# Router sums on TensorE: the product of x and g as the moving operand, the mean square as one more column, and modulation turned by transposes

## Chip, cores, metric

One core of one Trainium2 chip. The metric is the device time of one execution in microseconds (us), the median of several runs. All data are float32, and every product on TensorE appears in the trace as two weight loads (PEld) and two passes (PE).

## The reference, cut to what matters

Two layers of a diffusion trunk serve 128 prompt tokens and 128 sample tokens (T = 256, D = 1024). A vector per request group gives six modulation vectors per layer (`adaln_params`: silu(c) times w_ada, plus b_ada). Each layer runs a mixer (even: SSD and attention, odd: gated linear attention), adds its output to x, and then runs a mixture of experts:

```python
def rms_norm(x, w):
    y = xf * lax.rsqrt(jnp.mean(xf * xf, axis=-1, keepdims=True) + EPS)
def modulate(x, norm_w, shift, scale):
    return rms_norm(x, norm_w) * (1 + scale) + shift
# hier_moe(h = modulate(...)):
g_logit = t @ w_rg + b_rg          # 4 groups
e_logit = t @ w_re + b_re          # 16 experts
```

The best group and its two best experts are chosen per token, and 16 experts (gate, up, down; 6 MB of weights each) are applied.

With g = (1 + scale) times the norm's weight, the logits are rstd times the sum over features of x, g and the router weight, plus the sum of shift and the router weight, plus a bias. So the sums over features can be made from x before the root mean square is known. Both kernels do that.

## The kernel before, in words

x is kept transposed: `xT` has features on the partitions, in KT = 8 tiles of 128, and 256 token columns. Weights come through 12 slots of 1 MB (six in `ring`, six in other buffers); the SP queue issues the loads in a fixed order, each when TensorE has released the slot (`slot_used`). The order of all work is written out by hand, one program for each engine, tied by semaphores.

**Modulation.** `ada(i)` (L514) multiplies a quarter-wide set of rows into PSUM bank 7, four column groups of the array side by side. After eight of them a copy goes to `asum`, and `ada_turn` (L524) turns it: four products of `asum` with `pick`, eight columns of the identity. `ada_mods` (L1541 to L1555, on VectorE) adds the bias. This happens six times. Some `ada(i)` are used as fillers (`fill`, L1028) between the steps of layer 0's router.

**End of a mixer.** `out(c)` (L603, L973) makes two feature tiles of the mixer's output at a time. VectorE adds them to x (L1787 in layer 0, L1928 in layer 1) and releases `x_ready`. For each tile k ScalarE then squares x into `hT` (L1213, `sq`), and POOL makes XG = x times g (L480, `xg`). TensorE runs `tail(k)`: tails 0 and 1 after the second `out`, 2 and 3 after the third, 4 to 7 after the last. `tail(k)` is `stat` (L541) and `raw_logits` (L550):

- `stat`: two products with `hT` as 128-wide weights and two moving columns give the mean square per token in bank 0;
- `raw_logits`: two products of `WRG` (router weights times g, made on VectorE by `router_weights`, L1579) with 128 token columns of x, and one of the plain router weights with the two columns of shift. They use column group k % 4, so the sums lie in four partial sums in bank 3.

**The router's start** (`moe`, L993 and `router_norm`, L1587). VectorE copies the partial sums to `PARTS2` (L1590). TensorE folds the four partial sums into tokens by logits (L996). VectorE makes `FOLDB` from the shift sums (L1592, L1593), and one product with ones (L998) spreads them over the tokens. ScalarE has meanwhile taken the root of the mean square (L1218), as soon as `stat` was done; VectorE takes the reciprocal (L1595) and forms the logits (L1599, L1601); TensorE spreads the reciprocal over the partitions (L1002). Then VectorE makes hT = XG times that (L1605), ScalarE and POOL add the shift, TensorE turns hT into tokens, and VectorE chooses the experts. In layer 0 fillers stand between these steps on TensorE: `ada(32)` ahead of the fold, `ada(33)` between the logits and the spread reciprocal.

**The experts.** Two experts a pass ("pair"), eight passes a layer.

Of the kernel before, what the change touches and what calls it, by code (L numbers as in the profile page):

```python
# [20 lines left out]
ALU = mybir.AluOpType  # L21
# [81 lines left out]
def build(nc, A, O):  # L103
    with ExitStack() as ctx:
# [41 lines left out]
        lr = sb("lr", [LOWRANK + 1, 2 * T])  # L146
        tiny = sb("tiny", [P, 1024])
        need = ctx.enter_context(nc.sbuf_tensor("need", [P, 2], mybir.dt.int32))
        pref = sb("pref", [P, 4])
# [33 lines left out]

        XG = W(4).rearrange("p (k t) -> p k t", k=KT)
        WRG = W(5)[:, 1024:1536].rearrange("p (s k n) -> p s k n", s=NS, k=KT)
        FOLDB = W(5)[:, 1536:1600]
        PARTS2 = rstd[:, 0:2, :].rearrange("p a t -> p (a t)")[:, 0:T + NS]
# [28 lines left out]
        asum = rstd[:, 2:4, :].rearrange("p a t -> p (a t)")  # L216
        pick = cst[:, IDENT, :].rearrange("p (j r) -> p j r", r=32)[:, :, 0:NS]

# [203 lines left out]
        def _(pool):  # L422
# [48 lines left out]
            for l in range(2):  # L471
                if l:
                    pool.wait_ge(S("gy_turned"), 4)
                    pool.wait_ge(S("mods"), 6)
                else:
                    pool.wait_ge(S("yss"), 1)
                    pool.wait_ge(S("mods"), 3)
                for k in range(KT):
                    pool.wait_ge(S("x_ready"), (2 * l + 1) * KT + k + 1)
                    pool.tensor_tensor(XG[:, k, :].rearrange("p (s t) -> p s t", s=NS), xT[:, k, :].rearrange("p (s t) -> p s t", s=NS),  # L480
                                       mods[:, l, 32 + k, :][:, :, None].broadcast_to([P, NS, P]), ALU.mult).then_inc(S("xg"), 1)
# [7 lines left out]
        def _(pe):  # L489
# [34 lines left out]
            def ada_turn(unit):  # L524

                pe.wait_ge(S("ada_copied"), unit + 1)
                for c in range(4):
                    last = mm(pe, ps[:, 7, 8 * c:8 * c + 8], asum[:, c * P:(c + 1) * P], pick, True, True)
                last.then_inc(S("ada_turned"), 1)
# [10 lines left out]

            def stat(l, k):  # L541

                i = 2 * l + 1
                pe.wait_ge(S("sq"), KT * i + k + 1)
                for s in range(NS):
                    last = mm(pe, ps[:, 0, 2 * s:2 * s + 2], hT[:, k, tk(s)], C(MEAN_D)[:, 0:2], k == 0 and s == 0, k == KT - 1, shared=True)
                if k == KT - 1:
                    last.then_inc(S("ss"), 1)

            def raw_logits(l, k):  # L550

                i, j = 2 * l + 1, k % 4
                if k == 0:
                    pe.wait_ge(S("wrg"), l + 1)
                    pe.wait_ge(S("mods"), 3 * l + 3)
                pe.wait_ge(S("x_ready"), KT * i + k + 1)
                for s in range(NS):
                    mm(pe, ps[32 * j:32 * j + 32, 3, tk(s)], WRG[:, s, k, :], xT[:, k, tk(s)], k < 4 and s == 0, k >= 4, shared=True)
                last = mm(pe, ps[32 * j:32 * j + 32, 3, T:T + NS], wr[:, l, k, :], mods[:, l, 24 + k, :], False, k >= 4, shared=True)
                if k == KT - 1:  # L560
                    last.then_inc(S("parts"), 1)
# [23 lines left out]
            def even():  # L585
# [258 lines left out]
                def tail(k):  # L844
                    stat(0, k)
                    raw_logits(0, k)

# [13 lines left out]
            def odd():  # L861
# [107 lines left out]
                def tail(k):  # L969
                    stat(1, k)  # L970
                    raw_logits(1, k)

# [14 lines left out]
            def moe(l):  # L987
# [7 lines left out]
                for s in range(NS):  # L995
                    mm(pe, ps[:, 4, 32 * s:32 * s + 32], PARTS2[:, tk(s)], fold[:, :], True, True)  # L996
                pe.wait_ge(S("fold_bias"), l + 1)
                mm(pe, ps[:, 4, 64:128], C(ONES), FOLDB, True, True).then_inc(S("logits"), 1)  # L998
                fill(33, 34)
# [188 lines left out]
        def _(act):  # L1188
# [19 lines left out]
            def norm(i):  # L1208
# [5 lines left out]
                act.wait_ge(S("set_up"), 1)  # L1214
                act.wait_ge(S("ss"), i + 1)
                if i % 2:
                    act.wait_ge(S("sqrt_table"), i)
                    act.activation(tiny[:, RMS:RMS + 4], ps[:, 0, 0:4], ACT.Sqrt, bias=eps[:, :]).then_inc(S("rms"), 1)  # L1218
                    for k in range(KT):
# [290 lines left out]
        def _(dve):  # L1510
# [9 lines left out]
            for i in range(4):  # L1520
                dve.memset(pref[:, i:i + 1], float(4 - i)).then_inc(S("set_up"), 1)
            dve.memset(lr[:, :], 1.0).then_inc(S("set_up"), 1)
            dve.wait_ge(S("ident_in"), 16)
            step(dve.tensor_reduce(fold[:, :], C(IDENT).rearrange("p (j c) -> p c j", j=4), AX.X, ALU.add))
# [21 lines left out]
            def ada_mods(i):  # L1546
# [3 lines left out]
                tt(mods[:, l, u:u + 16, :].rearrange("p (j c) s -> p j c s", j=4),  # L1550
                   ps[:, 7, 0:32].rearrange("p (c j s) -> p j c s", c=4, j=4),
                   feat[:, BADA + 48 * l + u:BADA + 48 * l + u + 16].rearrange("p (j c) -> p j c", j=4)[:, :, :, None].broadcast_to([P, 4, 4, NS]), ALU.add).then_inc(S("mods"), 1)
# [25 lines left out]

            def router_weights(l):  # L1579

                for s in range(NS):
                    last = tt(WRG[:, s], wr[:, l], mods[:, l, 32:40, s:s + 1].broadcast_to([P, KT, 32]), ALU.mult)
                    if s == 0:
                        step(last)
                last.then_inc(S("wrg"), 1)

            def router_norm(l):  # L1587
# [3 lines left out]
                dve.wait_ge(S("parts_copied"), 2 * l + 2)  # L1591
                step(ts(FOLDB[:, 0:32], fold[:, :], PARTS2[:, T:T + 1], None, ALU.mult))  # L1592
                ts(FOLDB[:, 32:64], fold[:, :], PARTS2[:, T + 1:T + 2], None, ALU.mult).then_inc(S("fold_bias"), 1)  # L1593
                dve.wait_ge(S("rms"), 2 * l + 2)
                dve.reciprocal(tiny[:, RTOK:RTOK + 4], tiny[:, RMS:RMS + 4]).then_inc(S("rstd_tok"), 1)  # L1595
                dve.wait_ge(S("rstd_tok"), l + 1)
                dve.wait_ge(S("logits"), l + 1)
                lb, lg = t2(LBR, 20), t2(LG, 20)
# [4 lines left out]
                for a in range(2):  # L1603
                    dve.wait_ge(S("xg"), 8 * l + 4 * a + 4)
                    tt(hT[:, 4 * a:4 * a + 4, :], XG[:, 4 * a:4 * a + 4, :], ps[:, 5, 0:T][:, None, :].broadcast_to([P, 4, T]), ALU.mult).then_inc(S("h_mult"), 1)  # L1605

# [28 lines left out]
            def even():  # L1635
# [184 lines left out]
                probs_out(5)  # L1820
                router_weights(0)
                dve.wait_ge(S("part_added"), 4)
# [7 lines left out]
            def odd():  # L1830
# [86 lines left out]
                scale_outputs(1)  # L1917
                dve.wait_ge(S("gy_raw"), 2)
                router_weights(1)
                gate_outputs(0, 1)  # L1920
# [170 lines left out]
```

## Time and profile before

| | us |
|---|---|
| median of 3 runs (lowest, highest) | 1022.99 (1022.9, 1025.6) |
| the profiled execution | 1023.33 |
| its span, first to last instruction | 1021.0 |
| TensorE busy in the span | 966.4 |
| VectorE, ScalarE, POOL busy | 269.1, 202.1, 49.4 |
| DMA | 302.88 MB, mean 297 GB/s |

The profile is one execution, so lengths are read from it and set against its own 1023.33 us; 2.33 us of that lie outside its span. Times in rows count from the span's start. A row "x8" is eight instructions merged; its length runs from the first one's start to the last one's end. Layer 0's tails and router lie between 300 and 336 us, layer 1's between 728 and 764 us.

### The profile page before, as it was taken

The page shows a single profiled execution, that of the slowest core. Times are in us where ns is not written, and L with a number is a line of the kernel's source. Part 1 is how long each engine was busy: PE and PEld are TensorE (multiplying, and loading weights), DVE is VectorE, ACT ScalarE, POOL GpSimd, SP SyncE. Part 2 cuts the span into 40 slices and gives each one's busy share as a digit, 9 for nine tenths or more (in the row PEclk, how much of TensorE's full clock was granted, in tenths as well). Part 3 has the DMA queues.
Part 4 walks back from the last instruction along what each step waited for, and adds up shares of the span by engine and source line. Part 5 has one row for each costly group of instructions (what it writes and reads, how often), then busy time and mean ns, then how long its engine had stood idle before and what let it go on. Part 6 is the DMA issues. An engine that isn't in the chain of part 4 may idle for free.

```text
span 1021.0 us, 12937 instructions
## 1 busy us (share of the span) xinstructions
PE 966.4 (95%) x5306; PEld 604.1 (59%) x5306; DVE 269.1 (26%) x552; ACT 202.1 (20%) x413; POOL 49.4 (5%) x55
## 2 busy tenths in 40 slices
PE   5899999999999999999999799999979999999995
PEld 3677757867787445555553378877875444555533
DVE  2456552253523300000000424224142000000004
ACT  2224332222312310000000324113031000000003
POOL 0601220000001000000000000000110000000000
PEclk9899999999999999999999999999979999999998
DMA  9997357486596999999999632442826999999961
GB/s 363 333 369 251 134 194 253 162 303 243 170 403 263 394 393 424 424 425 424 424 424 412 194 124 83 127 163 62 326 108 258 392 422 425 425 424 425 423 259 42
DMA packets 84740, 302.88 MB, mean 297 GB/s; under 512 B 5261, under 2 KB 53143, under 8 KB 53975
## 3 DMA queue, kind: packets, MB, share of 16 engines
q1 hardware_dynamic: 76880, 295.91, 73.8%
q10 hardware_dynamic: 7047, 5.49, 1.7%
q0 software_dynamic: 768, 0.83, 0.4%
q8 instruction: 34, 0.56, 0.2%
q14 instruction: 11, 0.09, 0.0%
HBM read 298.81 MB, written 3.41 MB: 296 GB/s over the span
## 4 chain that ended last, share of the span: by engine, by line
PE 89%; DMA 4%; DVE 3%; ACT 1%; issue 1%; SPq 1%; DVEq 0%; ACTq 0%
PE ps L319 87%; PE ps L494 2%; DMA ring<-in_w_in_even_dram 2%; DMA conv<-in_w_ada_dram 2%; DVE hT L1605 0%; SPq L337 0%; DVE rstd L1564 0%; DVE hT L1570 0%; DVE tiny L1938 0%; ACT wide L1475 0%; DVE wide L2019 0%; ACT wide L1334 0%; DVE xT L1611 0%; DVE xT L1787 0%; DVE wide L2011 0%
## 5 line engine op out<-in xcount | busy, mean ns | idle before, releaser
L319 PE MATMUL ps<-ring,wide 128*64 128x512 f32 x768 | 171.0, 594 | 1.5 <-ACT wide L1470 1.5
L319 PE MATMUL ps<-hT,ring 128*128 128x256 f32 x576 | 128.8, 381 | 0.5 <-DMA ring<-in_w_in_even_dram 0.5
L319 PEld LDWEIGHTS ps<-hT,ring 128*128 128x128 f32 x576 | 108.1, 190 | 21.0 <-issue 5.6
L319 PE MATMUL ps<-conv,wide 128*64 128x512 f32 (+1 forms) x400 | 116.8, 585 | 0.9 <-DVE wide L1974 0.9
L319 PEld LDWEIGHTS ps<-ring,wide 128*64 128x64 f32 x768 | 53.7, 137 | 107.1 <-issue 105.1
L319 PEld LDWEIGHTS ps<-conv,wide 128*64 128x64 f32 x400 | 37.6, 137 | 74.3 <-issue 71.9
L319 PE MATMUL ps<-wide 128*128 (+4 forms) x480 | 75.8, 332 | 1.6 <-DVE wide L2011 1.6
L2019 DVE TENSOR_TENSOR wide<-wide,ps 128x512 f32<-128x512 f32 x16 | 16.8, 1053 | 203.3 <-PE ps L319 203.3
L319 PEld LDWEIGHTS ps<-wide,xtok 128*128 128x128 f32 x512 | 60.2, 197 | 13.5 <-issue 9.7
L319 PEld LDWEIGHTS ps<-wide 128*128 128x128 f32 (+1 forms) x480 | 59.2, 165 | 13.6 <-issue 4.4
L319 PE MATMUL ps<-wide,xtok 128*128 (+1 forms) x512 | 63.2, 283 | 2.3 <-ACT wide L1475 1.5
L319 PE MATMUL ps<-yatt,ring 128*128 128x256 f32 x256 | 56.8, 381 | 1.7 <-DVE yatt L1911 1.7
L319 PE MATMUL ps<-ring,hT 128*128 128x256 f32 x256 | 58.0, 387 | 0.0
L319 PE MATMUL ps<-zs,wide 128*64 128x512 f32 x128 | 57.6, 593 | 0.0
L319 PE MATMUL ps<-yatt,wide 128*64 128x512 f32 x128 | 57.6, 593 | 0.0
L319 PE MATMUL ps<-qT,wide 128*64 128x512 f32 x128 | 57.5, 592 | 0.0
L319 PEld LDWEIGHTS ps<-ring,hT 128*128 128x128 f32 x256 | 49.3, 194 | 9.6 <-issue 2.0
L2011 DVE COPY wide<-ps 128x512 f32<-128x512 f32 x16 | 11.1, 692 | 160.9 <-PE ps L319 160.9
L319 PEld LDWEIGHTS ps<-yatt,ring 128*128 128x128 f32 x256 | 48.1, 190 | 8.4 <-issue 2.1
L319 PE MATMUL ps<-ring,csilu 128*32 128x512 f32 x352 | 45.9, 620 | 1.1 <-ACT csilu L1206 1.1
L1452 ACT ACTIVATE wide<-ps 128x512 f32<-128x512 f32 x16 | 9.6, 597 | 152.6 <-PE ps L319 152.6
L319 PEld LDWEIGHTS ps<-zs,wide 128*64 128x64 f32 x128 | 17.4, 137 | 35.7 <-issue 35.7
(278 smaller groups left out, 947.9 us busy)
## 6 DMA issues: line engine op xcount, KB each, us to landing
ring<-in_w_down_exp_dram SPq DMA_DIRECT2D x64, 1024.0 KB, 11.8
conv<-in_w_gate_exp_dram SPq DMA_DIRECT2D x48, 1024.0 KB, 12.9
ring<-in_w_ada_dram SPq DMA_DIRECT2D x44, 1024.0 KB, 8.0
ring<-in_w_up_exp_dram SPq DMA_DIRECT2D x32, 1024.0 KB, 17.1
qT<-in_w_gate_exp_dram SPq DMA_DIRECT2D x16, 1024.0 KB, 15.4
zs<-in_w_up_exp_dram SPq DMA_DIRECT2D x16, 1024.0 KB, 15.2
yatt<-in_w_up_exp_dram SPq DMA_DIRECT2D x16, 1024.0 KB, 16.6
ring<-in_w_in_even_dram SPq DMA_DIRECT2D x14, 1024.0 KB, 7.1
```

What stands on the lines that cost most here:

```text
L319: return pe.matmul(out, lhsT, rhs, start=first, stop=last, skip_group_check=shared)
L494: return pe.transpose(out, in_, cst[0:n, IDENT, 0:n])
L1452: act.activation(YS[:, 0:512], ps[:, 0, :], ACT.Copy).then_inc(S("ys"), 1)
L2011: dve.tensor_copy(YS[:, 512:1024], ps[:, 1, :]).then_inc(S("ys"), 1)
L2019: tt(rows_of(HACT), row_order(SIL), row_order(ps[:, 3, :]), ALU.mult).then_inc(S("hact"), 1)
```

## The change

`stat` and `raw_logits` become one function of two products for each tile: the plain router weights times XG, whose rows get two more columns that hold the shift, and `mean_row` times the squares. `mean_row` is zero but for column 20, which is 1/D. `router_weights`, `WRG` and `FOLDB` go. XG now has rows of 258.

```diff
+        mean_row = sb("mean_row", [P, 32])
...
-        XG = W(4).rearrange("p (k t) -> p k t", k=KT)
-        WRG = W(5)[:, 1024:1536].rearrange("p (s k n) -> p s k n", s=NS, k=KT)
-        FOLDB = W(5)[:, 1536:1600]
+        XG = wide[...][:, 4 * 2048:4 * 2048 + KT * (T + NS)].rearrange("p (k t) -> p k t", k=KT)
...
 # POOL, ahead of its products of a layer
+                    pool.wait_ge(S("aux_out"), len(AUX))    
+                pool.tensor_copy(XG[:, :, T:T + NS], mods[:, l, 24:24 + KT, :]).then_inc(S("xg_shift"), 1)
...
 # TensorE, ada_turn
-                    last = mm(pe, ps[:, 7, 8 * c:8 * c + 8], asum[:, c * P:(c + 1) * P], pick, True, True)
+                    last = turn(ps[:, 7, c * P:(c + 1) * P], asum[:, c * P:(c + 1) * P])
...
-            def stat(l, k): ...
-            def raw_logits(l, k): ...
+            def router_sums(l, k):
+                j = k % 4
+                rows = ps[32 * j:32 * j + 32, 3, 0:T + NS]
+                if k == 0:
+                    pe.wait_ge(S("xg_shift"), l + 1)
+                pe.wait_ge(S("xg"), KT * l + k + 1)
+                mm(pe, rows, wr[:, l, k, :], XG[:, k, :], k < 4, False, shared=True)
+                pe.wait_ge(S("sq"), KT * (2 * l + 1) + k + 1)
+                last = mm(pe, rows[:, 0:T], mean_row[:, :], hT[:, k, :], False, k >= 4, shared=True)
+                if k == KT - 1:
+                    last.then_inc(S("parts"), 1)
...
 # TensorE, moe: the spread shift sums
-                pe.wait_ge(S("fold_bias"), l + 1)
-                mm(pe, ps[:, 4, 64:128], C(ONES), FOLDB, True, True).then_inc(S("logits"), 1)
+                for s in range(NS):
+                    last = mm(pe, ps[:, 4, 64 + 32 * s:96 + 32 * s], PARTS2[:, T + s:T + s + 1].broadcast_to([P, P]), fold[:, :], True, True)
+                last.then_inc(S("logits"), 1)
...
 # ScalarE, the router's root
-                act.wait_ge(S("ss"), i + 1)
+                act.wait_ge(S("logits"), i // 2 + 1)      # odd i; even i waits for ss as before
...
-                    act.activation(tiny[:, RMS:RMS + 4], ps[:, 0, 0:4], ACT.Sqrt, bias=eps[:, :])...
+                    act.activation(tiny[:, RMS:RMS + 4]..., ps[:, 4, 0:64]...[:, :, 20:22], ACT.Sqrt, bias=eps[:, :])...
...
 # VectorE
+            step(dve.memset(mean_row[:, :], 0.0))
+            step(dve.memset(mean_row[:, 20:21], 1.0 / D))
...
-            def router_weights(l): ...              # and its two calls, one with a wait for gy_raw
...
-                step(ts(FOLDB[:, 0:32], fold[:, :], PARTS2[:, T:T + 1], None, ALU.mult))
-                ts(FOLDB[:, 32:64], fold[:, :], PARTS2[:, T + 1:T + 2], None, ALU.mult).then_inc(S("fold_bias"), 1)
...
-                dve.wait_ge(S("logits"), l + 1)     # now implied by the wait for rms
```

`ada_mods` reads the turned sums at a stride of 32 columns, and L1605 reads XG's first 256 columns; their sizes stay.

## Rows read from the trace of the kernel before

**Rows 1.** The page: busy time and instructions, and the granted clock in 40 slices.
```profile
PE 966.4 (95%) x5306; PEld 604.1 (59%) x5306; DVE 269.1 (26%) x552; ACT 202.1 (20%) x413; POOL 49.4 (5%) x55
...
PEclk9899999999999999999999999999979999999998
```

**Rows 2.** The page: the chain that ended last, by engine.
```profile
PE 89%; DMA 4%; DVE 3%; ACT 1%; issue 1%; SPq 1%; DVEq 0%; ACTq 0%
```

**Rows 3.** Timeline of weight loads, layer 0's tails 2 and 3: start, us, engine, line, operation.
```profile
300.49 0.53 PEld L319 LDWEIGHTS ps<-cst,hT 128*128 128x128 f32 x4
...
301.62 0.52 PEld L319 LDWEIGHTS ps<-cst,hT 128*128 128x128 f32 x4
...
302.75 0.19 PEld L319 LDWEIGHTS ps<-yatt,ring 128*128 128x128 f32 x1
```

**Rows 4.** Timeline of TensorE: one head of `outputs(1)`, then the next head's first pass.
```profile
699.42 0.43 PE L319 MATMUL ps<-wide 128*64 128x256 f32 x1
699.44 0.43 PE L319 MATMUL ps<-conv,wide 128*64 128x256 f32 x1
...
700.44 0.48 PE L319 MATMUL ps<-xtok,conv 128*128 128x256 f32 x1
```

**Rows 5.** Window of TensorE, layer 1's tails 4 to 7: us, busy, clock, DMA share, GB/s.
```profile
746.29:750.98 4.69, 4.68 (x42) 1.00 0.68 238
```

**Rows 6.** Timeline of layer 1 to hT (bracket: idle before, and its releaser).
```profile
747.52 1.26 POOL L480 TENSOR_TENSOR wide<-xT,mods 128x256 f32<-128x256 f32 x2 [7.90 <-DVE xT L1928]
...
750.47 0.26 ACT L1218 ACTIVATE tiny<-ps,eps 128x4 f32<-128x4 f32 x1 [1.94 <-PE ps L319]
...
751.11 0.43 DVE L1590 COPY rstd<-ps 128x258 f32<-128x258 f32 x1 [3.02 <-PE ps L319]
...
751.59 0.63 PE L319 MATMUL ps<-fold,rstd 128*128 128x32 f32 x4 [0.61 <-DVE rstd L1590]
...
752.00 0.17 DVE L1595 RECIPROCAL tiny<-tiny 128x4 f32<-128x4 f32 x1
...
752.41 0.66 PE L319 MATMUL ps<-cst,tiny 128*128 128x128 f32 x4
...
753.46 2.35 DVE L1605 TENSOR_TENSOR hT<-wide,ps 128x1024 f32<-128x1024 f32 x2
```

**Rows 7.** Timeline of the same stretch in layer 0.
```profile
319.94 1.26 POOL L480 TENSOR_TENSOR wide<-xT,mods 128x256 f32<-128x256 f32 x2 [7.83 <-DVE xT L1787]
...
324.21 0.63 PE L319 MATMUL ps<-fold,rstd 128*128 128x32 f32 x4
...
325.02 1.07 PE L319 MATMUL ps<-ring,csilu 128*32 128x512 f32 x8
...
326.02 0.71 PE L319 MATMUL ps<-cst,tiny 128*128 128x128 f32 x4
...
326.82 2.35 DVE L1605 TENSOR_TENSOR hT<-wide,ps 128x1024 f32<-128x1024 f32 x2 [0.87 <-PE ps L319]
```

**Rows 8.** Timeline of weight loads: `ada_turn(5)`, eight passes of transposes, what follows.
```profile
348.06 0.97 PEld L319 LDWEIGHTS ps<-cst,rstd 128*128 128x128 f32 x8 [0.81 <-issue]
348.87 0.94 PEld L494 LDWEIGHTS ps<-cst,wide 128*128 128x128 f32 x8
349.98 0.13 PEld L319 LDWEIGHTS ps<-zs,wide 128*64 128x64 f32 x1 [0.17 <-issue]
```

**Rows 9.** Windows of TensorE in layer 1's router, columns as in rows 5.
```profile
749.90:753.30 3.40, 2.56 (x20) 1.00 1.01 426
754.00:767.60 13.60, 9.76 (x43) 0.50 0.01 1
```

**Rows 10.** Timeline of TensorE: the rank's ten passes in layers 0 and 1.
```profile
334.06 1.29 PE L319 MATMUL ps<-tiny,cst 128*128 128x16 f32 x10 [0.55 <-DVE tiny L1961]
...
760.70 2.32 PE L319 MATMUL ps<-tiny,cst 128*128 128x16 f32 x10 [0.97 <-DVE tiny L1961]
```

**Rows 11.** The chain in order of time: one pair of experts in layer 0.
```profile
502.51 27.98 PE ps L319 x144
```

**Rows 12.** DMA issues at 515 to 545 us: the load slowest to land, its median.
```profile
ring<-in_w_up_exp_dram SPq DMA_DIRECT2D x2, 1024.0 KB, 21.8
```

More of the change, by code:

```diff
@@ L182, in build @@
         HT = W(5)[:, 0:FE].rearrange("p (f c) -> p f c", f=FT)
-        XG = W(4).rearrange("p (k t) -> p k t", k=KT)
-        WRG = W(5)[:, 1024:1536].rearrange("p (s k n) -> p s k n", s=NS, k=KT)
-        FOLDB = W(5)[:, 1536:1600]
+        XG = wide[:, :, :].rearrange("p a n -> p (a n)")[:, 4 * 2048:4 * 2048 + KT * (T + NS)].rearrange("p (k t) -> p k t", k=KT)
         PARTS2 = rstd[:, 0:2, :].rearrange("p a t -> p (a t)")[:, 0:T + NS]
@@ L216, in build @@
         asum = rstd[:, 2:4, :].rearrange("p a t -> p (a t)")
-        pick = cst[:, IDENT, :].rearrange("p (j r) -> p j r", r=32)[:, :, 0:NS]
         pos, at = {}, 0
@@ L476, in _ @@
                     pool.wait_ge(S("yss"), 1)
+                    pool.wait_ge(S("aux_out"), len(AUX))
                     pool.wait_ge(S("mods"), 3)
+                pool.tensor_copy(XG[:, :, T:T + NS], mods[:, l, 24:24 + KT, :]).then_inc(S("xg_shift"), 1)
                 for k in range(KT):
                     pool.wait_ge(S("x_ready"), (2 * l + 1) * KT + k + 1)
-                    pool.tensor_tensor(XG[:, k, :].rearrange("p (s t) -> p s t", s=NS), xT[:, k, :].rearrange("p (s t) -> p s t", s=NS),
+                    pool.tensor_tensor(XG[:, k, 0:T].rearrange("p (s t) -> p s t", s=NS), xT[:, k, :].rearrange("p (s t) -> p s t", s=NS),
                                        mods[:, l, 32 + k, :][:, :, None].broadcast_to([P, NS, P]), ALU.mult).then_inc(S("xg"), 1)
@@ L539, in wait_h @@
                 pe.wait_ge(S("h_ready"), (i // 2 * KT + k + 1) * NS)
[L541 to L552, printed above, removed]
-                if k == 0:
[L554 to L559, printed above, removed]
+            def router_sums(l, k):
+                j = k % 4
+                rows = ps[32 * j:32 * j + 32, 3, 0:T + NS]
+                if k == 0:
+                    pe.wait_ge(S("xg_shift"), l + 1)
[3 more added lines that the diff above has]
+                last = mm(pe, rows[:, 0:T], mean_row[:, :], hT[:, k, :], False, k >= 4, shared=True)
                 if k == KT - 1:
@@ L844, in tail @@
                 def tail(k):
-                    stat(0, k)
-                    raw_logits(0, k)
+                    router_sums(0, k)
                 out(4)
@@ L969, in tail @@
                 def tail(k):
-                    stat(1, k)
-                    raw_logits(1, k)
+                    router_sums(1, k)
                 def out(c):
@@ L1214, in norm @@
                 act.wait_ge(S("set_up"), 1)
-                act.wait_ge(S("ss"), i + 1)
+                if i % 2:
+                    act.wait_ge(S("logits"), i // 2 + 1)
+                else:
+                    act.wait_ge(S("ss"), i // 2 + 1)
                 if i % 2:
                     act.wait_ge(S("sqrt_table"), i)
-                    act.activation(tiny[:, RMS:RMS + 4], ps[:, 0, 0:4], ACT.Sqrt, bias=eps[:, :]).then_inc(S("rms"), 1)
+                    act.activation(tiny[:, RMS:RMS + 4].rearrange("p (s n) -> p s n", s=NS),
+                                   ps[:, 4, 0:64].rearrange("p (s n) -> p s n", s=NS)[:, :, 20:22], ACT.Sqrt, bias=eps[:, :]).then_inc(S("rms"), 1)
                     for k in range(KT):
@@ L1550, in ada_mods @@
                 tt(mods[:, l, u:u + 16, :].rearrange("p (j c) s -> p j c s", j=4),
-                   ps[:, 7, 0:32].rearrange("p (c j s) -> p j c s", c=4, j=4),
+                   ps[:, 7, :].rearrange("p (c j r) -> p j c r", c=4, j=4)[:, :, :, 0:NS],
                    feat[:, BADA + 48 * l + u:BADA + 48 * l + u + 16].rearrange("p (j c) -> p j c", j=4)[:, :, :, None].broadcast_to([P, 4, 4, NS]), ALU.add).then_inc(S("mods"), 1)
@@ L1577, in norm @@
                     last.then_inc(S("h_scaled"), 1)
[L1579 to L1585, printed above, removed]
             def router_norm(l):
@@ L1604, in router_norm @@
                     dve.wait_ge(S("xg"), 8 * l + 4 * a + 4)
-                    tt(hT[:, 4 * a:4 * a + 4, :], XG[:, 4 * a:4 * a + 4, :], ps[:, 5, 0:T][:, None, :].broadcast_to([P, 4, T]), ALU.mult).then_inc(S("h_mult"), 1)
+                    tt(hT[:, 4 * a:4 * a + 4, :], XG[:, 4 * a:4 * a + 4, 0:T], ps[:, 5, 0:T][:, None, :].broadcast_to([P, 4, T]), ALU.mult).then_inc(S("h_mult"), 1)
             def residual(l, c, count):
@@ L1820, in even @@
                 probs_out(5)
-                router_weights(0)
                 dve.wait_ge(S("part_added"), 4)
@@ L1917, in odd @@
                 scale_outputs(1)
-                dve.wait_ge(S("gy_raw"), 2)
-                router_weights(1)
                 gate_outputs(0, 1)
```

## The prediction

> **What bounds the kernel now.** I read the page first. TensorE is busy 95% of the span and no other engine over 26% [rows 1]; the chain that ended last is 89% TensorE and 4% DMA [rows 2]. So a microsecond taken from TensorE's program counts one to one, unless a transfer or another engine is next in line at that place. Then I read the timeline around the two routers, since all but the turning of the modulation happens there. A pair of tails lasts 2.26 us, from its first weight load to that of the next `out` [rows 3]. It is weight loads and switches between full and quarter-width weights that fill it, not columns: each tail holds ten passes with 2 or 128 moving columns. Tails 4 to 7 run without a gap for 4.69 us at full clock [rows 5]. After them the work is a chain over three engines up to L1605, the product that makes hT [rows 6, 7].
>
> **Pairs 0-1 and 2-3.** Five products for each tile become two, both on column group k % 4, of 258 and 256 moving columns. How two groups share the array is seen in one head of `outputs(1)`: four products of 256 columns, in program order two for the lower half and then two for the upper, take 1.02 us up to the next weight load, and the second row starts 0.02 us after the first [rows 4]. A new pair of tails has the same form, so it costs 1.02 in place of 2.26: 1.24 less, twice a layer, 2.48 us. POOL's product and ScalarE's square of these tiles are made during the `out` between, so TensorE waits for neither.
>
> **Tails 4 to 7.** Here cover disappears. Before, TensorE was late and everything else ready; now tail 7 waits for POOL's product of its tile, which before stood off the path. In layer 1 POOL's last two products end at 747.52 + 1.26 = 748.78 [rows 6]; the `out` before them comes 2.48 earlier, so at 746.30. A release costs 0.05 (the copy at L1590 ends at 751.54, the fold starts at 751.59), tail 7 alone at most the 1.02 of rows 4, and the copy started 0.13 after the last pass [rows 5, 6]: 747.50 in place of 751.11, **3.6 us earlier**. In layer 0 the same sum from 319.94 + 1.26 gives a copy that ends at 320.35. There `ada(32)` stands between tail 7 and the fold. It takes 1.0 (as `ada(33)`, 325.02 to 326.02) and can fill only the three groups that tail 7 leaves, so the fold starts at 320.4 to 321.1 in place of 324.21 [rows 7]; I take 320.8, **3.4 earlier**. POOL's new copy of 16 columns comes before its products, behind waits that were met long before (POOL had been idle for 7.8 us even between products), and delays nothing.
>
> **The chain behind.** The root now waits for the folded sums. Layer 1 from the copy at 0: it ends at 0.43, the fold starts at 0.48. Fold and spread shift are now eight passes of 0.11 to 0.13 with a latency of 0.28 on the last: four last 0.63 [rows 6], eight about 1.08, so 1.56. Then 0.10 to release ScalarE, 0.26 for the root, 0.03, 0.17 for the reciprocal [rows 6]: 2.12. TensorE spreads it in 0.05 + 0.66, VectorE forms the logits meanwhile, and L1605 starts at about 2.97. Before it was 753.46 - 751.11 = 2.35: **0.6 later**. In layer 0 `ada(33)` hides the root: it starts 0.2 later behind the two more passes and ends 2.02 after the fold's start, when the reciprocal has been ready for 0.3. So L1605 is **0.2 later** relative to the fold. FOLDB's two operations, `router_weights` and its wait fall away where VectorE was waiting anyway; I count them at nothing. What is queued behind ScalarE's longer wait is only the shift for hT, which needs L1605 first.
>
> **Turning the modulation.** From first load to the next operation's, eight passes of `ada_turn` take 0.81 and of transposes 1.11, of which a switch of array form is part [rows 8]. So each of six turns costs between nothing and 0.3 more; nearest is 0.1, since the passes stand at the same distance and only the last ones carry 128 columns in place of 8. The first hides behind the opening loads: 0.5 us in all, ends 0 and 1.5.
>
> **The clock.** In layer 1's router the granted clock is 1.2 GHz from 754.0 to 767.6, after a stretch in which TensorE was busy for 2.56 of 3.40 us [rows 9]; in layer 0, with fillers, it stays at 2.4. The new TensorE program idles more ahead of the fold, so the clock may fall before fold and spread. At half clock ten passes take 2.32 in place of 1.29 [rows 10], 0.10 more a pass: twelve passes, up to 1.3 us. No row says which; I take half, 0.6.
>
> **The sum.** Layer 0: -3.4 + 0.2 = -3.2. Layer 1: -3.6 + 0.6 = -3.0. Turns +0.5, clock +0.6. Total -5.1 against the profiled execution's 1023.33, so 1018.2; the median of the runs shown is 0.34 lower, so 1017.9. Both gains pass on: a pair of experts holds TensorE for 27.98 us [rows 11], a slot's next load may take that long, and the slowest takes 21.8 [rows 12]; even if no load started earlier, 3.2 fits into the 6.2 left. With the ends of these terms (turns 0 to 1.5, clock 0 to 1.3, fold 0.3 either way) the likeliest case spans 1016.5 to 1020.
>
> **Rivals.**
> *Less overlap on the array.* If tile 1's first product may start only when tile 0's second has, two passes more stand in line: a pass of 256 columns holds its group for about 0.21 us (the four of a group in 0.9 [rows 4]), so a pair takes about 1.45 and four pairs lose 1.7 us; with no overlap at all, at 8 x 0.21 = 1.7 a pair, they lose 2.7. That gives 1019.6 to 1020.6. Rows 4 speak against it: the operand `conv` is read 0.02 us after the first product's start, and that can't be the second product, which shares the first one's group. Chance 0.10. The Trainium skill, page "TensorE: Matmul & The Clock Gate", section "Part 3: Packing small matmuls — row/col tiling", says that matmuls start and end strictly in program order, which would be this rival; rows 4 disagree with the page.
> *The clock falls earlier and costs more.* If it falls ahead of tails 6 and 7 in layer 1, their eight passes of 0.21 double, up to 1.7 us more; if it is at half for two of layer 0's fillers, 2 x 0.85 more. That gives 1018.5 to 1021.5. For it: TensorE idles about 0.6 us between tails 5 and 6 and uses a quarter of the array in 7. Against it: layer 0's fillers. Chance 0.18.
> *Slower.* Layer 0's router loses the clock as layer 1's does. There `ada(33)` to `ada(39)` stand between tail and experts. If it stayed at half for 13.6 us as in rows 9, dense work would come up to 6.8 us later; with 1.3 more in layer 1 that makes -5.1 - 0.6 + 1.3 + 6.8 = +2.4, 1025.4. It decides when the half-clock stretch in layer 0 exceeds about 9 us. Against it: seven fillers of 1 us each. Chance 0.06.
> *Nothing comes of it.* The experts' loads bound the layer, so that an earlier start ends in a wait for a slot: about 1022 to 1023. Against it the 6.2 us above; chance 0.05. That the sums are wrong in kind (a product left out, a part still made twice) I see nowhere in the diff.
>
> **How the numbers follow.** The likeliest case has 0.61 and predicts 1017.9. A measurement of this kernel can tell about 0.3%, 3.1 us, from no change, so faster means below 1019.9: nearly all of the likeliest case (0.57), a third of less overlap (0.04), a third of the early clock fall (0.06), together 0.67. Slower is the slow rival, 0.06, and 0.02 of the case in which nothing comes of it, whose new waits could cost. The rest is 0.25. The range goes from 1015.6, below the likeliest case's low end by what a luckier clock in layer 1's router could give back, to 1021.5, which takes in less overlap and the early fall.
>
> **What would show it.** In the profile after: pairs of tails at about 1.0 us from load to load; tail 7's first load released by POOL L480's successor, with a gap of about 0.6 us ahead of tail 6; the root after the fold's passes, and from the copy to L1605 about 3.0 us in layer 1; L1605 at about 323.6 in layer 0; an unchanged 28.4 us a pair of experts. The prediction is wrong if pairs of tails take 1.5 us, if the granted clock in 316 to 340 us falls to half, or if TensorE starts to wait for landings in the experts.

## The result and the profile after

| | before | after |
|---|---|---|
| median of 4 runs (lowest, highest), us | 1023.45 (1022.9, 1025.6) | 1013.92 (1013.47, 1014.56) |
| the profiled execution, us | 1023.33 | 1013.47 |
| its span, us | 1021.0 | 1011.7 |

The ratio is 0.9905, 95% interval 0.9889 to 0.992: the change makes the kernel faster, by 9.5 us. Predicted were 5.1 us and 1017.9; 1013.92 lies below the range's low end of 1015.6.

From the page of the kernel after: busy time, the granted clock in 40 slices, and the chain that ended last by engine.

```profile
PE 955.1 (94%) x5190; PEld 585.7 (58%) x5190; DVE 267.3 (26%) x546; ACT 202.2 (20%) x413; POOL 49.8 (5%) x57
...
PEclk9799999999999999999999899999979999999997
...
PE 89%; DMA 4%; DVE 4%; ACT 1%; issue 1%; SPq 1%; DVEq 0%; POOL 0%; ACTq 0%
```

TensorE has lost 11.3 us of busy time and is still 89% of the chain [rows 1, 2]; POOL is now in the chain's list, for its product of tile 6 (0.62 us in each layer), which holds up tail 6.

Where the time went is read from starts of instructions that all the kernels have. The table gives the stretches between them, in us, for the kernels of this study (the experiments are told below). "out" is the first pass of a layer's `out`, "hT" the first product at VectorE's L1605 (L1590 after), "rank" the first of the ten passes, "gather" the first pass of `wide` and `xtok`, "experts" VectorE's first product of an expert's gate and up. Three columns are left out because no kernel moves them: hT to rank is 7.24 (within 0.01) in both layers, and the experts of layer 1, from the first to the last of VectorE's products of gate and up, are 198.06. The first column starts with the first pass that reads `wdt`; the loads ahead of it took 58.4 to 60.7 us, without pattern.

| kernel | `wdt` to out, layer 0 | out to hT | rank to gather | gather to experts | experts 0 to out, layer 1 | out to hT | rank to gather | gather to experts |
|---|---|---|---|---|---|---|---|---|
| before | 226.47 | 41.03 | 2.22 | 20.96 | 357.05 | 39.17 | 3.13 | 21.78 |
| before_again | 226.48 | 41.03 | 2.22 | 20.95 | 357.09 | 39.18 | 3.13 | 21.98 |
| after | 223.99 | 37.54 | 2.46 | 20.50 | 356.59 | 36.66 | 2.11 | 21.59 |
| after_again | 223.97 | 37.55 | 2.46 | 20.50 | 356.57 | 36.66 | 2.10 | 21.59 |
| after_timed | 225.66 | 37.54 | 2.46 | 20.50 | 357.49 | 36.66 | 2.11 | 21.59 |
| turn_only | 223.97 | 40.57 | 2.22 | 20.50 | 357.09 | 39.18 | 3.13 | 22.08 |
| sums_only | 226.48 | 37.89 | 2.46 | 20.96 | 358.73 | 36.66 | 3.13 | 22.11 |
| turn_3 | 224.84 | 42.72 | 2.21 | 20.96 | 357.15 | 39.86 | 3.13 | 21.95 |
| turn_rest | 223.97 | 40.57 | 2.21 | 20.50 | 357.11 | 39.17 | 3.13 | 22.21 |
| root_early | 223.97 | 37.54 | 2.21 | 20.50 | 357.04 | 36.21 | 3.14 | 22.06 |
| busy_router | 223.97 | 37.55 | 2.45 | 20.50 | 356.59 | 36.66 | 2.10 | 21.59 |
| dve_last | 223.98 | 37.31 | 2.22 | 20.50 | 357.27 | 36.34 | 3.13 | 22.07 |
| no_fill | 223.97 | 37.31 | 2.21 | 20.50 | 357.29 | 35.89 | 3.13 | 22.35 |
| all_four | 223.98 | 37.31 | 2.21 | 20.50 | 357.25 | 35.89 | 2.11 | 20.01 |

The rows "before" and "after" already show the surprise: only -3.49 and -2.51, the two stretches from out to hT, are where the sums are made. -2.48 comes ahead of layer 0's `out`, -0.46 between layer 0's gather and its experts, -0.46 ahead of layer 1's `out`, -1.02 and -0.19 behind layer 1's rank. Start and end give back 1.0, the gather of layer 0 starts 0.24 later; the sum is -9.4, as the spans differ.

**The sums.** Timeline of the kernel after, layer 0's turn 4 with the pair of tails behind it (weight loads), then the tails' passes; these answer to [rows 3]. In both kernels the pair behind turn 4 is tails 0 and 1; [rows 3] call it 2 and 3.

```profile
297.68 0.58 PEld L494 LDWEIGHTS ps<-cst,rstd 128*128 128x128 f32 x4
298.42 0.15 PEld L317 LDWEIGHTS ps<-wide,wr 128*32 128x32 f32 x4 [0.17 <-issue]
298.67 0.34 PEld L317 LDWEIGHTS ps<-hT,mean_row 128*32 128x32 f32 x4
299.42 1.59 PEld L317 LDWEIGHTS ps<-yatt,ring 128*128 128x128 f32 x8 [0.41 <-issue]
```

```profile
298.43 0.64 PE L317 MATMUL ps<-wide,wr 128*32 128x258 f32 x4
298.89 0.61 PE L317 MATMUL ps<-hT,mean_row 128*32 128x256 f32 x4
```

A pair lasts 1.00 from load to load (299.42 - 298.42), 1.02 was predicted. Four passes of x and g from both tiles stand before the first pass of the squares. In program order tile 0's product of squares comes before tile 1's product of x and g; on the array the two column groups ran side by side, each in its own order.

The first pair of layer 1 before, its first pass and the next `out`'s:

```profile
728.18 0.50 PE L319 MATMUL ps<-cst,hT 128*128 128x2 f32 x4
...
730.33 7.17 PE L319 MATMUL ps<-yatt,ring 128*128 128x256 f32 x32
```

That is 730.33 - 728.18 = 2.15, as for the second pair of either layer. The 2.26 of [rows 3] is counted from a weight load, and is that of the only pair that follows a turn.

Timeline of the kernel after, layer 1 from the load of tail 4 to hT; this answers to [rows 6].

```profile
738.49 0.15 PEld L317 LDWEIGHTS ps<-wide,wr 128*32 128x32 f32 x4 [0.33 <-issue]
...
739.42 1.26 POOL L480 TENSOR_TENSOR wide<-xT,mods 128x256 f32<-128x256 f32 x2 [6.84 <-DVE xT L1910]
...
740.09 0.62 PE L317 MATMUL ps<-wide,wr 128*32 128x258 f32 x2 [0.53 <-POOL wide L480]
...
740.73 0.41 PE L317 MATMUL ps<-wide,wr 128*32 128x258 f32 x1
...
741.92 0.43 DVE L1578 COPY rstd<-ps 128x258 f32<-128x258 f32 x1 [1.94 <-PE ps L317]
742.40 0.97 PEld L317 LDWEIGHTS ps<-fold,rstd 128*128 128x128 f32 x8 [1.10 <-DVE rstd L1578]
742.40 1.08 PE L317 MATMUL ps<-fold,rstd 128*128 128x32 f32 x8 [0.62 <-DVE rstd L1578]
743.57 0.26 ACT L1211 ACTIVATE tiny<-ps,eps 128x4 f32<-128x4 f32 x1 [3.13 <-PE ps L317]
743.93 0.18 DVE L1581 RECIPROCAL tiny<-tiny 128x4 f32<-128x4 f32 x1 [1.58 <-ACT tiny L1211]
...
744.17 0.71 PE L317 MATMUL ps<-cst,tiny 128*128 128x128 f32 x4 [0.68 <-DVE tiny L1581]
...
744.97 2.35 DVE L1590 TENSOR_TENSOR hT<-wide,ps 128x1024 f32<-128x1024 f32 x2
```

The bracket at 740.09 is the predicted gap ahead of tail 6 (0.53, told as 0.6), with POOL as its releaser. Tail 7's first pass starts at 740.73, 0.05 behind the end of POOL's second product (739.42 + 1.26 = 740.68), and the copy 1.19 behind that pass, where 1.15 was predicted. From the copy to hT it is 744.97 - 741.92 = 3.05 (2.97 predicted, 2.35 before). The links of that chain have their predicted lengths, but for the 0.10 between root and reciprocal, which was put at 0.03.

The same stretch of layer 0, which answers to [rows 7]:

```profile
318.06 0.43 DVE L1578 COPY rstd<-ps 128x258 f32<-128x258 f32 x1 [1.94 <-PE ps L317]
318.71 0.97 PEld L317 LDWEIGHTS ps<-fold,rstd 128*128 128x128 f32 x8 [0.84 <-DVE rstd L1578]
...
319.72 1.06 PE L317 MATMUL ps<-ring,csilu 128*32 128x512 f32 x8
319.88 0.27 ACT L1211 ACTIVATE tiny<-ps,eps 128x4 f32<-128x4 f32 x1 [3.31 <-PE ps L317]
...
321.52 2.35 DVE L1590 TENSOR_TENSOR hT<-wide,ps 128x1024 f32<-128x1024 f32 x2 [0.32 <-PE ps L317]
```

Here `ada(32)` runs beside the end of tail 7 and the copy (which ends at 318.49) and holds the fold until 318.71, and `ada(33)` hides the root. Fold to hT is 2.81 against 2.61 before: the 0.2 predicted.

**The turns.** Weight loads of `ada_turn(5)` after, to be set beside [rows 8]:

```profile
343.00 0.42 PEld L494 LDWEIGHTS ps<-cst,rstd 128*128 128x128 f32 x4 [0.81 <-issue]
343.38 0.91 PEld L494 LDWEIGHTS ps<-cst,wide 128*128 128x128 f32 x8
344.46 0.13 PEld L317 LDWEIGHTS ps<-zs,wide 128*64 128x64 f32 x1 [0.17 <-issue]
```

It says x4, where the products said x8: a transpose of float32 data is one load and one pass, a product is two of each. The turn takes 343.38 - 343.00 = 0.38 in place of 0.81.

**The clock.** Windows of TensorE after, in layer 1's router (us, busy, clock, DMA share, GB/s), and the rank and gather from its timeline; these answer to [rows 9, 10].

```profile
744.90:751.70 6.80, 3.68 (x16) 0.50 0.06 23
751.70:755.10 3.40, 2.07 (x17) 1.00 0.00 0
755.10:758.50 3.40, 3.40 (x19) 0.50 0.02 5
```

```profile
752.21 1.29 PE L317 MATMUL ps<-tiny,cst 128*128 128x16 f32 x10 [0.98 <-DVE tiny L1943]
754.32 5.47 PE L317 MATMUL ps<-wide,xtok 128*128 128x128 f32 x32 [0.82 <-DVE wide L1960]
```

Before, the clock stood at 1.2 GHz without a break from 754.0 to 767.6. Now a stretch at 2.4 GHz lies inside, and the rank falls into it: 1.29, not 2.32. The second difference is at 245 us, far from the sums. The same window in the kernel before, in the kernel after, and in a later execution of the kernel after (after_timed):

```profile
245.40:248.80 3.40, 3.40 (x19) 0.50 1.11 401
```

```profile
245.40:248.80 3.40, 3.40 (x24) 1.00 1.09 404
```

```profile
245.40:248.80 3.40, 3.40 (x10) 0.50 1.06 398
```

TensorE is busy throughout in all three, but at half clock in the first and the third. What that costs is 225.66 - 223.98 = 1.68, by the table. The stretch ahead of it does not tell the second from the third:

```profile
242.00:245.40 3.40, 1.08 (x18) 1.00 1.01 391
```

```profile
242.00:245.40 3.40, 1.09 (x21) 1.00 1.02 381
```

TensorE was as idle there in the kernel after (first) as in after_timed (second). Executions that were only timed differ too: of 13 of the kernel before on one chip, the six with a mean granted clock of 0.975 or 0.976 took 1024.59 to 1026.44 us, the seven at 0.980 or 0.981 took 1022.24 to 1024.30.

The experts are as they were: one pair from the chain of the kernel after, against [rows 11].

```profile
496.99 27.97 PE ps L317 x144
```

### The profile page after: what moved, and what is told of

Its sections match the earlier page's. It is cut to its first block, busy times and chain, and to the rows that moved or that the text cites. A ratio compares the mean times of both kernels' runs of the same rounds, so it can differ in the third digit from the quotient of the medians.

```text
span 1011.7 us, 12701 instructions
## 1 busy us (share of the span) xinstructions
PE 955.1 (94%) x5190; PEld 585.7 (58%) x5190; DVE 267.3 (26%) x546; ACT 202.2 (20%) x413; POOL 49.8 (5%) x57
## 4 chain that ended last, share of the span: by engine, by line
PE 89%; DMA 4%; DVE 4%; ACT 1%; issue 1%; SPq 1%; DVEq 0%; POOL 0%; ACTq 0%
PE ps L317 86%; PE ps L494 3%; DMA ring<-in_w_in_even_dram 2%; DMA conv<-in_w_ada_dram 2%; DVE hT L1590 0%; SPq L335 0%; DVE rstd L1560 0%; DVE hT L1566 0%; DVE tiny L1920 0%; ACT wide L1469 0%; DVE xT L1772 0%; DVE wide L2001 0%; ACT wide L1328 0%; DVE xT L1596 0%; DVE wide L1993 0%
## 5 line engine op out<-in xcount | busy, mean ns | idle before, releaser
L317 PEld LDWEIGHTS ps<-wide,xtok 128*128 128x128 f32 x512 | 60.0, 196 | 13.7 <-issue 9.7
```

The costliest lines, as they stand in the source:

```text
L317: return pe.matmul(out, lhsT, rhs, start=first, stop=last, skip_group_check=shared)
```

## Experiments

Two theories stood at the start. One: the unpredicted 4 us come from the transposes, one pass in place of two, and from their shift of the program against the clock. The rival: they come from the sums, whose gain I had put too low.

**turn_only and sums_only: the two halves of the change.** turn_only is the kernel before with

```diff
-                    last = mm(pe, ps[:, 7, 8 * c:8 * c + 8], asum[:, c * P:(c + 1) * P], pick, True, True)
+                    last = turn(ps[:, 7, c * P:(c + 1) * P], asum[:, c * P:(c + 1) * P])
```

and the new stride in `ada_mods`; sums_only is the changed kernel with these lines undone.

> The kernel before, with the turning of the modulation by transposes alone. Theory A (a transpose is one pass in place of a product's two, so a turn has 4 passes in place of 8 and is 0.26 to 0.44 us shorter; five of six turns lie on TensorE's path): 1.3 to 2.2 us less than before, ratio about 0.998. Theory B (a turn costs what it did, and the unforeseen gain is the clock's alone): within 0.5 us of before, apart from what the clock does.

> The changed kernel with the turning by products, as before: the router sums alone. Theory A: 5.5 to 6.2 us less than before through tails and chain, and up to 2 more where the clock stays up in layer 1's router, so 7 to 8 us less; slower than the whole change by the 1.3 to 2.2 of the turns. Theory B: as fast as the whole change, 9 to 10 us less than before.

turn_only: ratio to before 0.9968 (0.9957 to 0.9979), median 1020.67. sums_only: 0.9922 (0.9907 to 0.9937), median 1016.62. Both halves gain. In the table turn_only has -0.46 from out to hT (turn 4) and -0.46 from gather to experts (turn 5), and -2.50 ahead of layer 0's `out`. sums_only has -3.14 and -2.51 in the two routers, and nothing ahead of layer 0's `out`. So the sums are worth 5.65 in the routers, less than the 6.2 predicted, and the rival falls. turn_only's gain of 3.6 by the medians is more than the 1.3 to 2.2 of theory A: in its profile 1.7 of the 3.4 is the stretch at 245, which is gone. The profiled execution of sums_only (1020.09) is the slowest of its five; layer 1's start takes 358.73 in it, with 6.8 us at half clock from 604.7.

**before_again and after_again: do the stretches at half clock belong to the program?** Both kernels unchanged, once more, on the chip of the two above.

> The kernel before, unchanged, for a second profile. If the falls of the granted clock belong to the program, they come at the same places again: at half from 245 to 249, 607 to 611 and 754 to 768 us. If they depend on the execution, some are missing or moved by a few us, and the stretch from 245 to 256 us is up to 1.6 us shorter.

> The changed kernel, unchanged, for a second profile. If the falls belong to the program: none at 245 us, half from 745 to 752 and 755 to 758.5 us, the rank at full clock in 1.3 us. If they depend on the execution, other stretches, and a span that differs by 1 to 3 us.

1024.4 and 1012.34 us. Leaving out the opening loads and the last experts, both have their stretches where they had them, shifted by about a microsecond: the kernel before at 246.6, 584.5, 608.4 and 755.2, the one after at 569.6, 576.5, 743.7 and 754.0, and none at 245. By these two profiles the falls belong to the program. A later run took half of that back (after_timed, below).

**turn_3 and turn_rest: which turn removes the half-clock stretch at 245?** Turn 3 ends shortly before it.

```diff
+                    last = (turn(ps[:, 7, c * P:(c + 1) * P], asum[:, c * P:(c + 1) * P]) if unit == 3 else
+                            mm(pe, ps[:, 7, 8 * c:8 * c + 8], asum[:, c * P:(c + 1) * P], pick, True, True))
```

(turn_rest has `unit != 3`.)

> The kernel before with transposes in the fourth turn alone (unit 3, at about 237 us, just ahead of the wait after which the clock falls at 245). Theory K (the kind of work in that turn lets the clock fall or stay): no fall at 245 us, the stretch from the first quarter-width product to the first output product about 1.6 us shorter than the 226.5 of before. Theory P (the turns ahead of it shift the work against the clock's own rhythm): the fall stays, 226.0 to 226.5 us.

> The kernel before with transposes in all turns but the fourth. Theory K: the fall at 245 stays, and that stretch is 225.6 us or so, 0.9 less than before by two shorter turns. Theory P: no fall at 245, the stretch 224.0 us as in the changed kernel.

Neither theory held: the stretch at 245 is gone in both (224.84 and 223.97 in the table). Each is one execution. turn_3 came out at 1025.88, turn_rest at 1021.16; executions of the kernel before on that chip took 1023.23 to 1025.15. The window of turn_3 in which it pays, TensorE in layer 0's third `out`, between two pairs of tails:

```profile
302.70:306.10 3.40, 3.40 (x9) 0.50 1.02 422
```

Out to hT costs 42.72 there, 1.69 more than before. With either small edit the fall was absent, and with one of them another stood elsewhere; whether the edit or the execution did it, one execution each can't tell (after_timed, below). What the table does show is what the turns themselves give: turn_rest leaves turn 3 as it was and stands at 223.97 like the kernel after, so turn 3 gives nothing (TensorE waits for ScalarE behind it, 2.3 us in the kernel after and 2.1 in turn_rest), and turns 1 and 2 give 224.84 - 223.97 = 0.87.

**root_early: is the root's longer wait a cost?** In the changed kernel ScalarE waits for fold and spread shift together; here for the fold alone. The shift goes to another bank.

```diff
-                    mm(pe, ps[:, 4, 32 * s:32 * s + 32], PARTS2[:, tk(s)], fold[:, :], True, True)
+                    last = mm(pe, ps[:, 4, 32 * s:32 * s + 32], PARTS2[:, tk(s)], fold[:, :], True, True)
+                last.then_inc(S("folded"), 1)
...
-                act.wait_ge(S("logits"), i // 2 + 1)
+                act.wait_ge(S("folded"), i // 2 + 1)
```

> The changed kernel with the root released by the fold alone, ahead of the two products that spread shift (these go to a bank of their own). If the root behind the spread shift costs what the chain shows (four more passes of 0.11): 0.4 us less in layer 1 from the copy to hT (2.6 in place of 3.05), nothing in layer 0, where a filler hides it; in the time 0.4, within noise. If VectorE's logits are the last to arrive instead: no change.

The chain did what was expected. VectorE's timeline of root_early, layer 1:

```profile
741.72 0.43 DVE L1579 COPY rstd<-ps 128x258 f32<-128x258 f32 x1 [1.94 <-PE ps L317]
743.28 0.18 DVE L1582 RECIPROCAL tiny<-tiny 128x4 f32<-128x4 f32 x1 [1.14 <-ACT tiny L1212]
```

and hT follows at 744.32, 2.60 behind the copy in place of 3.05. But the time did not move: 1014.2, ratio 0.9907 (0.989 to 0.9923). The window of TensorE shows why:

```profile
744.70:758.30 13.60, 9.60 (x43) 0.50 0.03 12
```

The whole router of layer 1 is at half clock again, as before the change. The rank takes 1.03 more, the gather 0.47 more: in this execution a gain of 0.45 on the chain was paid for threefold.

**busy_router: does work that nobody needs keep the clock up?** Products whose result is not read fill layer 1's router, as the `ada` fillers do in layer 0.

```diff
+                        elif i in (34, 35, 37):
+                            for j in range(8 if i == 37 else 4):
+                                mm(pe, ps[32 * (j % 4):32 * (j % 4) + 32, 7, :], csilu[:, 0, :], cst[:, 0:4, :].rearrange("p a b -> p (a b)"), True, True)
```

> The changed kernel with idle TensorE time in layer 1's router filled by products that nobody reads (two sets of four behind the spread reciprocal, two behind the transposes; they add 16 products and leave nothing out). If the clock's fall there costs what rows at either level show: half clock between 745 and 758 us gone, the gather 3.6 in place of 5.5 us, 1.5 to 2 us less in all. Rival: the added products stand in front of transposes and rank and cost what the clock gives back, within 0.5 us of the changed kernel.

1012.67, ratio 0.9886 (0.9867 to 0.9905): below the changed kernel's 0.9905, but the intervals overlap. TensorE's timeline and windows of busy_router:

```profile
746.88 1.96 PE L494 MATMUL ps<-cst,hT 128*128 128x128 f32 x16
...
752.85 5.35 PE L317 MATMUL ps<-wide,xtok 128*128 128x128 f32 x31 [0.82 <-DVE wide L1963]
```

```profile
743.40:746.80 3.40, 3.40 (x17) 0.50 0.10 43
746.80:753.60 6.80, 5.94 (x52) 1.00 0.01 4
753.60:757.00 3.40, 3.40 (x18) 0.50 0.00 0
```

The sixteen transposes run at full clock, 1.96 where the kernel after needs 3.68 (the busy time of its first window above). That buys nothing, since VectorE's choice of experts is the longer chain: hT to rank stays 7.25. The gather, which is on the path, still meets half clock at 753.60. So the expected gain of 1.5 to 2 did not come in the profiled execution: no stretch of the table differs from the kernel after by more than 0.02. The mean granted clock was higher than there in all four executions (0.983 to 0.987 for 0.978 to 0.981).

**dve_last: is POOL's product what holds tail 7 back?** VectorE makes x times g of tile 7, behind its residual.

```diff
-                for k in range(KT):
+                for k in range(KT - 1):
...
+                tt(XG[:, 7, 0:T].rearrange("p (s t) -> p s t", s=NS), xT[:, 7, :].rearrange("p (s t) -> p s t", s=NS),
+                   mods[:, l, 39, :][:, :, None].broadcast_to([P, NS, P]), ALU.mult).then_inc(S("xg7"), 1)
```

**all_four** is dve_last, root_early and busy_router together, with twelve filling products behind the second norm. **after_timed** is the changed kernel itself, on the same chip as these two.

> The changed kernel with the product of x and g of the last tile of each layer made by VectorE, right behind that tile's residual, in place of GpSimd; all else as in the changed kernel. Theory (GpSimd's product holds tail 7 back): in layer 1 the product starts at VectorE at once and takes 0.3 to 0.5 us where GpSimd needed 0.53 to 0.67 and started behind its own tile 6, so tail 7's sums start 0.2 to 0.6 us earlier there; in layer 0 the same gain. Together 0.4 to 1.0 us: about 1013.2, 1012.6 to 1013.8. Rival (tail 7 waits for the mean square's operand or for TensorE's own products anyway): tail 7 starts within 0.1 us of where it does, no change, 1013.9. Other rival (the clock's falls move with the small shift, as in the earlier runs): 1 to 4 us slower, 1015 to 1018, with a new stretch at half clock that the trace shows.

> The changed kernel with four things put together: the last tile's product of x and g on VectorE, the root released by the sums alone (root_early), the filling products in layer 1's router (busy_router), and twelve filling products on TensorE behind the second norm. The fillings compute nothing that is used. Theory (each gain is its own and the clock is kept up by work, so they add): 0.4 to 1.0 of the last tile, 0.45 a layer from the root, 1 to 2 from the router's clock: 2 to 4 below the changed kernel, 1010 to 1012, with the rank and the gather of layer 1 at full clock. Rival (a fall comes at some stretch whatever is filled, the falls only move): 1012 to 1015, and the stretches at half clock sum to as much as in the changed kernel, at other places.

> The changed kernel itself, timed beside the other two on the same chip, so that they can be set against it. Every theory: 1013 to 1014.6, the half-clock stretches at the same places as in its earlier profiles (569 to 574, 576 to 584, 744 to 751, 754 to 758), none at 245. If the falls depended on the chip and not on the program, they would stand elsewhere and the time would differ by 1 us or more.

| | median, us (lowest, highest) | ratio to before (95%) |
|---|---|---|
| after_timed | 1015.09 (1014.24, 1015.72) | 0.9904 (0.9884, 0.9925) |
| dve_last | 1015.35 (1014.63, 1015.79) | 0.9909 (0.9888, 0.9929) |
| all_four | 1010.81 (1009.03, 1012.02) | 0.986 (0.9836, 0.9883) |

dve_last gains 0.23 and 0.32 from out to hT against the kernel after, the low end of what was expected: POOL's product does hold tail 7 back. (The expectation's 0.53 to 0.67 for POOL's product is misread; it takes 0.61 each time, VectorE's 0.43.) It loses 0.68 in layer 1's start and 1.02 + 0.48 behind layer 1's rank, where its clock stays low for 13.7 us, as the second rival said. Against after_timed, which had the stretch at 245 and dve_last had not, the time is the same. all_four reaches what it was expected to. Its window in layer 1's router (all engines: PE, PEld, DVE, ACT, POOL, then clock):

```profile
743.90:758.00 14.10, 11.72 (x94) 7.90 (x94) 11.62 (x41) 7.80 (x16) 2.09 (x2) 1.00 0.14 58
```

Full clock from end to end; rank to gather 2.11, gather to experts 20.01, and the two chains short as well. The twelve products behind the norm show no gain (357.25 in the table, within what the other kernels have).

after_timed missed its expectation: 1015.09 is above 1014.6, the stretch at 245 is back (shown above), and layer 1's start has its stretches at 579.9 and 603.8. The one in the router is where it was, 747.2 to 754.0 with a full stretch behind. dve_last, all_four and no_fill ran on the same chip, have the same program as the kernel after up to 245 us, and show no fall there. So of the kernel after, the fall at 245 is a matter of the execution, not of the chip, and the router's pattern, seen in all three profiles, so far is not.

**no_fill: is it the filling?** all_four without any filling product.

> all_four without any filling product: the changed kernel with the last tile's x and g on VectorE and the root released by the sums alone. Theory (the shorter chain is real, and what keeps the clock up in all_four is the filling): from the first product of out to the modulation 37.3 in layer 0 and 35.9 in layer 1, as in all_four; the router of layer 1 at half clock over the rank's passes, rank to gather 3.1 and gather to the first expert's product 22.1 against 2.1 and 20.0 there; so about 2.5 to 3.5 above all_four by the ratio to the kernel before, 0.989 to 0.990, and no faster than the changed kernel. Rival (the filling does nothing, and the falls stand where they stand by the instants of the work alone): rank to gather 2.1 without filling too, and the ratio within 0.1% of all_four's 0.986.

1014.32, ratio 0.9899 (0.9883 to 0.9914), as the theory had it. Out to hT keeps 37.31 and 35.89. Windows of all engines and TensorE's timeline of no_fill:

```profile
745.10:758.70 13.60, 10.99 (x49) 10.49 (x50) 9.20 (x37) 7.19 (x14) 1.61 (x2) 0.50 0.01 2
```

```profile
750.57 2.32 PE L317 MATMUL ps<-tiny,cst 128*128 128x16 f32 x10 [0.98 <-DVE tiny L1949]
```

Rank to gather 3.13, gather to experts 22.35. By the table the filling gives 1.02 + 2.34 = 3.36 us; the medians differ by 3.5, the ratios by 0.0039, some 4.0 us. That it is the clock, and not one lucky execution, the mean granted clocks say: 0.984 to 0.991 in all_four's four executions, 0.976 to 0.983 in no_fill's five. The shorter chain alone shows no gain in the time (0.9899 against after_timed's 0.9904). all_four is faster than both kernels of this study: 4.3 us below after_timed on one chip. Between their profiled executions 0.23 + 0.77 (the chains) and 1.58 (the gather) belong to its edits; 1.68 is the stretch at 245, which after_timed had in its profile and all_four had not. all_four's profiled execution (1012.02) is the slowest of its four; no trace shows what the two at 0.991 (1009.03 and 1009.86) were spared.

## Why the prediction was wrong

- **Pairs 0-1 and 2-3**: right in kind and price (1.00 for 1.02), too large in size. The term was 1.24 a pair; three of the four pairs gave 1.05. A pair before took 2.15 there, not the 2.26 of the one pair that was read, and the `out` that precedes a pair lasts 0.1 longer now (7.10 for 7.01). The tail's first weights are now loaded at 738.49 as their pass starts, behind a gap (0.33 <-issue); before, the load at 727.97 stood 0.21 ahead of its pass.
- **Tails 4 to 7**: right in mechanism. POOL holds up tails 6 and 7. Copy earlier by 3.2 in layer 1 (from `out`: 36.82 before, 33.61 after), predicted 3.6; the missing 0.4 is the pairs' just named. Layer 0's fold is 3.7 earlier, 0.4 of which is turn 4; the 3.3 left answer to 3.4 predicted.
- **The chain behind**: 0.7 for 0.6 in layer 1, 0.2 for 0.2 in layer 0. Right. root_early shows that 0.45 of the 0.7 is the wait for the two shift products. One row more was not predicted: the gather of layer 0 starts 0.24 later. VectorE idles 1.66 us ahead of its first product behind the rank (L1952), 1.30 before; dve_last, root_early, no_fill and all_four do not have it, and its cause stays open.
- **Turning the modulation: this step failed.** It took +0.5 and gave 0 as its lower end. Measured: -0.82 for turns 1 to 3 (after_timed against before, both with the half-clock stretch; all of it from turns 1 and 2), -0.35 in layer 0's tails on top of the sums (37.54 - 37.89), -0.46 for turn 5, together -1.6. The prediction read the second row of [rows 8], transposes x8, as one turn's four transposes of two passes each. They were eight transposes of one pass: the reading carried the products' two passes over to an operation whose count in the kernel would have told. A turn takes 0.38 in place of 0.81. That it could cost no less than before had no reason behind it.
- **The clock: this step failed too, and by more.** It took +0.6, for half clock in layer 1's fold. The fold ran its eight passes in 1.08, at 2.4 GHz. In its place the clock gave 1.68 back at 245 us, 0.46 ahead of layer 1's `out` (root_early, the same program in that stretch, has half clock at 601 and takes 357.04 like the kernel before) and 1.2 in layer 1's rank and gather: -3.3 in the profiled execution. In after_timed, with the stretch at 245 there again and 0.44 lost ahead of layer 1's `out`, the clock gives -0.8. The difference is luck of the execution, and how much of the 9.5 us between the medians the clock made is open by as much. So the term looked at one place, with one sign, while every stretch at half clock in the kernel was open to a shift.
- **The sum** of the routers was -6.2 and is -5.65; turns and clock are -1.6 and -3.3 in the profiled execution, for +1.1. Start, end and layer 0's gather give back 1.2.
- **Less overlap on the array** (0.10) is refuted by the passes at 298.43 and 298.89. The Trainium skill says on the page named with that rival ("TensorE: Matmul & The Clock Gate", section "Part 3: Packing small matmuls — row/col tiling") that matmuls start and end in program order. By that order the prediction's estimate for a pair was 1.45; pairs take 1.00, and here the measurement decides.
- **The clock falls earlier** and **slower** did not come: layer 0's router and layer 1's tails are at 2.4 GHz throughout. turn_3, the kernel nearest to them, shows that they are no fancy: one fall between layer 0's tails cost it 1.7. **Nothing comes of it**: no; pairs of experts are unchanged and the earlier start passes through.

## What to carry to other kernels

Count passes of an operation by its instances in the program before a merged row prices it, above all where an instruction changes kind (product to transpose). Where a kernel has stretches at half clock, a shift of tenths of a microsecond or a mere repetition can move them, so a change's own gain is read from stretches between marks at equal clock, and the range is made wide by what the stretches there cost. And a chain of small steps on other engines is best shortened together with something that keeps TensorE at work through it: shorter alone showed no gain in the time here, and adding the filling took off 3.5 us.

## What was not expected of the hardware

- A float32 transpose of 128 x 128 is one pass, 0.11 us behind the last (sixteen in 1.96 in busy_router); a float32 product is two.
- The stretch at 245 us stands in both profiles of the kernel before, in sums_only and in one of three of the kernel after. The Trainium skill says on the page "TensorE: Matmul & The Clock Gate", section "Part 1: The HAM clock gate (the "warmup" mystery)", that the watch on the array's activity runs free and does not start with the kernel, so that one kernel can meet its changes at other instants. The rows at 245 agree; the router of layer 1 showed its pattern in all three profiles of the kernel after, and its first stretch at 1.2 GHz moved with the program (754.0 before, 744.9 after).
- Products that no one reads, put on TensorE while the chain ran over VectorE, went with a clock of 2.4 GHz for the rank and the gather behind them in all_four: gather to experts in layer 1 went from 22.35 (no_fill) to 20.01. They do not ensure it: in busy_router, with the same products in the router, the clock was at 1.2 GHz from 743.4 to 746.8 and from 753.6 to 757.0.
